# Reordering the joints of a three-layer transformer kernel on one core: branch weights by column pair, tile-by-tile norm into retention, separate banks, sparse attention's end

### What is the reference?

```python
# end of the first block
branch = einsum('bsnc,ncd->bsnd', ys, w_branch)        # 4 branches, 256 -> 1024 each
gates = sigmoid(gate_logit.reshape(bsz, seq, 4, 1024))
x = x + sum(gates * branch, axis=2) @ w_out
h = rms_norm(x, mlp_norm_g)
x = x + square(relu(h @ w_up)) @ w_down
x = rms_norm(x, final_norm_g)
# retention layer: 4 heads, dk = 256, dv = 512
normed = rms_norm_2(x, mix_norm_pre[0])
q, k, v, g = split(normed @ ret_w_in)                   # rotate_pairs on q and k
o = (q k^T * decay) v                                   # in chunks of 128 tokens
o = o * rsqrt(mean(o * o) + eps)
mixed = (o * silu(g)) @ ret_w_out
x = x + rms_norm_2(mixed, mix_norm_post[0])
normed = rms_norm_2(x, ffn_norm_pre[0])
x = x + rms_norm_2(swiglu_ffn(normed, ffn_w_in[0], ffn_w_out[0]), ffn_norm_post[0])
# sparse attention layer: shared K/V from x, three branches (compressed blocks, selected
# blocks, window), gated sum, @ nsa_w_out, post norm; then the second FFN as above
```

### What does the change do?

- The four branch weight chunks are laid out by column pair (all four branches in one chunk) and multiplied in that order, with eight banks in rotation; GpSimd makes eleven of the twelve gate additions instead of eight.
- From down to retention, the sum of squares is taken per half row as each half product ends, the two norms' scales are worked out together per 128-token tile, and each tile is scaled, transposed and split by itself. Retention's first head takes its values chunks first, token tile by token tile.
- The last retention head is transposed after the first chunk of the retention output product, not before it.
- The second column halves of the retention, FFN and sparse attention output products go to two `aux` banks.
- At the end of sparse attention some weight splits, a transpose and a copy change places.

Cut to its core:

```diff
+RET_AT = [dict(v=0, q=2, k=3, g=4)] + [dict(q=0, k=1, v=2, g=4)] * 3
...
-            return (aux[:, 4, :], aux[:, 5, :], acc[0][:, :], acc[1][:, :])[m % 4]
+            return (aux[:, m % 8 - 4, :] if m % 8 >= 4 else
+                    (aux[:, 4, :], aux[:, 5, :], acc[0][:, :], acc[1][:, :])[m % 4])
...
-        def product_w(pe, c, g, ah, al, k0, nk, total, ready=None, at=0, last=True, toks=(0, 1)):
+        def product_w(pe, c, g, ah, al, k0, nk, total, ready=None, at=0, last=True, toks=(0, 1), mid=None, second=False):
             c, g = (c if isinstance(c, At) else At(c)), (g if isinstance(g, At) else At(g))
             if 0 in toks:
                 take(pe, c)
             s = c.mod(SLOTS)
             for t in toks:
-                if k0 == 0:
+                if k0 == 0 and not second:
                     claim(pe, g + t)
-                out = acc[(g + t).mod(2)][:, :]
+                out = second_banks(t) if second else acc[(g + t).mod(2)][:, :]
                 tok = slice(t * P, (t + 1) * P)
                 for kk in range(nk):
                     k = k0 + kk
-                    if ready and t == 0:
+                    if ready and (t == 0 or toks == (1,)):
                         pe.wait_ge(*ready(k))
+                    if mid and kk == mid[0]:
+                        mid[1]()
                     cols = slice((at + kk) * WW, (at + kk + 1) * WW)
                     mm(out, ah[:, k, tok], wh[:, s, cols], start=(k == 0))
...
+        def second_banks(t):
+            return aux[:, 4 + t, :]
+        def wide_bank(g0, cg, t):
+            return second_banks(t) if cg else acc[(g0 + t) % 2][:, :]
...
                                                gains[:, slot, k:k + 1], hi[:, k, :].bitcast(F32),
                                                ALU.mult, ALU.subtract).then_inc(norm_lo, 1)
+        def tile_bank(t, k):
+            c0 = (k % 2) * SEQ + t * P
+            return aux[:, k // 2, c0:c0 + P]
+        def tile_pe(pe, m, n, t):
+            pe.wait_ge(xn_out, TT * m + t + 1)
+            for k in range(KT):
+                if t and k % 2 == 0:
+                    pe.wait_ge(tile_lo, 16 * n + k + 2)
+                tr = nc.tensor.transpose(tile_bank(t, k), xn[:, t, k * P:(k + 1) * P], ident[:])
+                if k % 2:
+                    tr.then_inc(tile_turned, 1)
+        def tile_act(act, m, n, t, ks, slot, dst):
+            for k in ks:
+                if k % 2 == 0:
+                    act.wait_ge(tile_turned, 8 * m + 4 * t + k // 2 + 1)
+                nc.scalar.activation(dst[:, k, t * P:(t + 1) * P], tile_bank(t, k), ACT.Copy, scale=gains[:, slot, k:k + 1]
+                                     ).then_inc(tile_hi, 1)
+        def tile_dve(dve, n, t, ks, slot, dst, hi):
+            for k in ks:
+                if k % 2 == 0:
+                    dve.wait_ge(tile_hi, 16 * n + KT * t + k + 2)
+                nc.vector.scalar_tensor_tensor(dst[:, k, t * P:(t + 1) * P], tile_bank(t, k), gains[:, slot, k:k + 1],
+                                               hi[:, k, t * P:(t + 1) * P].bitcast(F32), ALU.mult, ALU.subtract
+                                               ).then_inc(tile_lo, 1)
+        def tiled(n, t):
+            return lambda k: (tile_lo, 16 * n + KT * t + k + 1)
...
             g.tensor_tensor(small[:, 2, :], small[:, 0, :], mhalf[:], ALU.pow).then_inc(ro_r, 1)
-            for n in range(1, 3):
-                for j in range(4):
-                    pool.wait_ge(branch_out, 4 * n + j + 1)
-                    if n == 2:
-                        pool.wait_ge(mix_sum, j + 1)
+            for j in range(4):
+                for n in range(1, 4 if j < 3 else 3):
+                    pool.wait_ge(branch_out, 4 * j + n + 1)
+                    if n > 1:
+                        pool.wait_ge(mix_sum, 2 * j + n - 1)
                     a, b = gate[:, 2 * j:2 * j + 2, :], gate[:, n * KT + 2 * j:n * KT + 2 * j + 2, :]
-                    g.tensor_tensor(a, a, b, ALU.add).then_inc(mix_sum, 1)
+                    g.tensor_tensor(a, a, b, ALU.add).then_inc(mix_sum if n < 3 else mix_ready, 1)
...
-            norm_pool(pool, 2)
+            for t in range(TT):
+                pool.wait_ge(xg_sq, 2 * t + 2)
+                g.tensor_scalar(stat[:, t, 4:5], stat[:, t, 0:1], EPS, None, ALU.add).then_inc(rstd_step, 1)
+                rstd_steps[0] += 1
+                pool.wait_ge(rstd_step, rstd_steps[0])
+                g.tensor_scalar(stat[:, t, 5:6], stat[:, t, 4:5], EPS, None, ALU.mult).then_inc(rr_pow, 1)
+            for t in range(TT):
+                pool.wait_ge(rr_sum, t + 1)
+                g.tensor_tensor(stat[:, t, 7:8], stat[:, t, 6:7], mhalf[:, 0:1], ALU.pow).then_inc(rr_pow, 1)
+                g.tensor_tensor(rstd[:, t:t + 1], means[:, t:t + 1], mhalf[:, 0:1], ALU.pow).then_inc(rr_pow, 1)
...
             split_hi(act, START["down"] + 3)
             hid1_hi(At(15), 15, slice(30, 32))
-            for i in range(1, 16):
+            def down_squares(cg, t):
+                cols = slice(cg * WW, (cg + 1) * WW)
+                act.wait_ge(xg_out, 4 * cg + 2 * t + 2)
+                wait(act, xg_sq, 4 * cg + 2 * t)
+                a.activation(dsq[:], x[:, t, cols], ACT.Square, scale=D ** -0.5, accum_out=stat[:, t, 2 * cg:2 * cg + 1]
+                             ).then_inc(xg_sq, 1)
+                act.wait_ge(xg_sq, 4 * cg + 2 * t + 1)
+                a.activation(dsq[:], xg1[:, t, cols], ACT.Square, scale=D ** -0.5,
+                             accum_out=stat[:, t, 2 * cg + 1:2 * cg + 2]).then_inc(xg_sq, 1)
+            for i in range(1, 8):
                 split_hi(act, START["down"] + i + 3)
-            norm_act_squares(act, 2, x_after("down"))
-            norm(3, 0, 2, hh, lambda t: [(first_done, t + 1)])
+            for t in range(TT):
+                down_squares(0, t)
+            for i in range(8, 15):
+                split_hi(act, START["down"] + i + 3)
+            down_squares(1, 0)
+            tile_act(act, 0, 0, 0, range(0, 8), 2, hh)
+            down_squares(1, 1)
+            tile_act(act, 0, 0, 1, range(0, 8), 2, hh)
+            split_hi(act, START["ret"] + 2)
             def yt_out(h):
                 for kk in range(4):
...
                         wide_unit(act, name, cg, t)
-                        a.activation(junk[:, t, :], acc[(g0 + 2 * cg + t) % 2][:], ACT.Square, scale=D ** -0.5,
+                        a.activation(junk[:, t, :], wide_bank(g0, cg, t), ACT.Square, scale=D ** -0.5,
                                      accum_out=psums[:, t, cg:cg + 1]).then_inc(post_sq, 1)
...
-            for n in range(4):
-                for j in range(4):
-                    if j == 2 and n < 3:
-                        split_lo(dve, START["branch"] + n + 3)
-                    m = 4 * n + j
-                    if j < 3:
-                        dve.wait_ge(branch_done, 3 * n + j + 1)
+            for j in range(4):
+                for n in range(4):
+                    if n in (1, 3):
+                        split_lo_half(dve, START["branch"] + j + 3, n // 2)
+                    m = 4 * j + n
+                    if n < 3:
+                        dve.wait_ge(branch_done, 3 * j + n + 1)
                     else:
-                        dve.wait_ge(mm_done, START["branch"] + n + 1)
-                    if n == 0:
+                        dve.wait_ge(mm_done, START["branch"] + j + 1)
+                    if m == 0:
                         group_out(dve, GROUP["gates"] + 14)
                         group_out(dve, GROUP["gates"] + 15)
                     gg = gate[:, n * KT + 2 * j:n * KT + 2 * j + 2, :].rearrange("p k n -> p (k n)")
                     v.tensor_tensor(gg, gg, branch_bank(m), ALU.mult).then_inc(branch_out, 1)
-                    if n == 3:
-                        dve.wait_ge(mix_sum, 4 + j + 1)
-                        dve.wait_ge(branch_out, m + 1)
-                        aa = gate[:, 2 * j:2 * j + 2, :]
-                        v.tensor_tensor(aa, aa, gate[:, n * KT + 2 * j:n * KT + 2 * j + 2, :], ALU.add).then_inc(mix_ready, 1)
-                        if j:
-                            mix_lo(j - 1)
+                    if n == 1 and j:
+                        mix_lo(j - 1)
+            dve.wait_ge(mix_sum, 8)
+            dve.wait_ge(branch_out, 16)
+            v.tensor_tensor(gate[:, 6:8, :], gate[:, 6:8, :], gate[:, 3 * KT + 6:3 * KT + 8, :], ALU.add).then_inc(mix_ready, 1)
             mix_lo(3)
-            split_lo(dve, START["branch"] + 6)
             def add_to_x(name, per):
...
                     v.scalar_tensor_tensor(r1[:, s % 2, 1], rr, 0.0, rr, ALU.max, ALU.mult).then_inc(sq_ready, 1)
-            add_to_x("down", 8)
-            dve.wait_ge(rstd_ready, 3 * TT)
+            def down_part(cg, t):
+                cols = slice(cg * WW, (cg + 1) * WW)
+                g = GROUP["down"] + 2 * cg + t
+                wide_unit(dve, "down", cg, t)
```

(190 more changed lines are left out.)

32 lines of the change are left out of this document (16 added, 16 removed).

### What did one profiled run look like?

How to read it: one execution, slowest core, us unless ns; L and a number is a source line. 1 busy time by engine, 2 the same in 40 slices (tenths; PEclk the granted TensorE clock), 3 DMA queues, 4 the chain that set the end, 5 groups by cost and what they waited for, 6 DMA issues and landing times.

```text
span 1303.1 us, 19063 instructions
## 1 busy us (share of the span) xinstructions
PE 1225.7 (94%) x7404; PEld 1086.1 (83%) x7404; DVE 774.3 (59%) x946; ACT 598.7 (46%) x825; POOL 172.2 (13%) x175
## 2 busy tenths in 40 slices
PE   6999999998899999799998799999799987999997
PEld 6899999997788887788887688887699866888875
DVE  5744664457688544554445577763576855777642
ACT  6635654443444333354334444443476754544431
POOL 1000000013122200311010122220101101222200
PEclk9989989998899999899999899999899988999999
DMA  9343343544355555444354445554534234455530
GB/s 354 111 163 130 120 156 132 191 161 162 129 185 177 215 193 193 158 162 161 141 183 161 145 172 186 190 194 169 193 131 161 69 128 161 162 189 187 190 111 33
DMA packets 32002, 212.00 MB, mean 163 GB/s; under 512 B 4197, under 2 KB 4861, under 8 KB 7624
## 3 DMA queue, kind: packets, MB, share of 16 engines
q1 hardware_dynamic: 28936, 201.68, 43.4%
q0 software_dynamic: 2720, 9.26, 2.1%
q10 hardware_dynamic: 288, 0.23, 0.1%
HBM read 210.08 MB, written 1.07 MB: 162 GB/s over the span
## 4 chain that ended last, share of the span: by engine, by line
PE 83%; issue 6%; DVE 4%; ACT 4%; DMA 1%; POOL 1%; SPq 0%; DVEq 0%; POOLq 0%; ACTq 0%
PE acc L385 44%; PE acc L470 17%; PE acc L472 9%; PE aux L385 6%; PE acc L425 1%; PE acc L429 1%; PE acc L427 1%; DMA raw<-in_stream 1%; ACT wh L358 1%; PE aux L1993 1%; PE aux L524 1%; PE aux L2054 1%; DVE x L1464 1%; ACT ns L1025 1%; DVE wl L366 1%
## 5 line engine op out<-in xcount | busy, mean ns | idle before, releaser
L358 ACT ACTIVATE wh<-raw 128x2048 fp32r<-128x2048 f32 x190 | 364.2, 1917 | 311.3 <-PE acc L385 195.0
L366 DVE TENSOR_TENSOR wl<-raw,wh 128x2048 fp32r<-128x2048 f32 x130 | 298.0, 2294 | 288.2 <-ACT wh L358 288.0
L470 PE MATMUL acc<-hx,wh 128*128 128x512 f32 x960 | 338.3, 396 | 0.8 <-DVE hx L1375 0.8
L472 PE MATMUL acc<-hx,wl 128*128 128x256 f32 x960 | 270.4, 282 | 0.0
L385 PE MATMUL acc<-hx,wh 128*128 128x256 f32 x1280 | 240.7, 290 | 2.2 <-DVE hx L539 1.9
L470 PEld LDWEIGHTS acc<-hx,wh 128*128 128x128 f32 x960 | 181.5, 189 | 43.3 <-issue 1.9
L385 PEld LDWEIGHTS acc<-hx,wh 128*128 128x128 f32 x1280 | 206.1, 198 | 5.9 <-issue 2.9
L385 PE MATMUL acc<-hx,wl 128*128 128x256 f32 x640 | 184.4, 288 | 0.0
L472 PEld LDWEIGHTS acc<-hx,wl 128*128 128x128 f32 x960 | 183.2, 191 | 0.0
L373 DVE TENSOR_TENSOR wl<-raw,wh 128x1024 fp32r<-128x1024 f32 x120 | 154.0, 1283 | 36.2 <-ACT wh L358 36.2
L385 PEld LDWEIGHTS acc<-hx,wl 128*128 128x128 f32 x640 | 126.4, 198 | 0.0
(11 more groups left out here) (306 smaller groups left out, 1806.2 us busy)
## 6 DMA issues: line engine op xcount, KB each, us to landing
raw<-in_stream SPq DMA_DIRECT2D x190, 1024.0 KB, 4.8
bias_b<-in_bias POOLq DMA_DIRECT2D x7, 512.0 KB, 3.7
grow<-in_grows POOLq DMA_DIRECT2D x4, 512.0 KB, 4.5
nbias<-strip POOLq DMA_DIRECT2D x4, 512.0 KB, 4.3
x<-in_x SPq DMA_DIRECT2D x2, 512.0 KB, 4.1
y<-x SPq DMA_DIRECT2D x1, 1024.0 KB, 3.9
decay<-in_decay POOLq DMA_DIRECT2D x1, 512.0 KB, 3.9
growb<-in_grows POOLq DMA_DIRECT2D x1, 512.0 KB, 3.9
```

What stands on the lines that cost most here:

```text
L358: nc.scalar.activation(wh[:, s, :], raw[:, s, :], ACT.Copy).then_inc(hi_ready, 1)
L366: nc.vector.tensor_tensor(wl[:, s, :], raw[:, s, :], wh[:, s, :].bitcast(F32), ALU.subtract).then_inc(lo_ready, 1)
L470: nc.tensor.matmul(out[:, :], wh[:, s, cols], hx[:, k].rearrange("p a n -> p (a n)"), start=(k == 0), stop=False, skip_group_check=True)
L472: last = nc.tensor.matmul(out[:, 0:SEQ], wl[:, s, cols], hh[:, k, :], start=False, stop=(k == KT - 1), skip_group_check=True)
```

### What were the times without the change?

| | before |
|---|---|
| Median of 3 runs | 1305.91 us |
| Profiled execution | 1305.2 us, span 1303.1 us, mean granted clock 0.962 |
| PE busy | 1225.7 us (94%) |
| VectorE busy | 774.3 us (59%) |
| ScalarE busy | 598.7 us (46%) |
| GpSimd busy | 172.2 us (13%) |
| DMA | 212.00 MB, mean 163 GB/s |
| Chain that ended last | PE 83%, issue 6%, DVE 4%, ACT 4% |

### What was predicted before the run?

TensorE, busy for 94% of the span, sets the end, so only its waits at joints and the clock lost around them can be won. Five joints give 21.5 us, less 1.5 us makes 20 us: 1286 us, range 1277 to 1297.

### Faster or slower?

Change in run time: -2.4%.

The changed kernel took 1273.2 us (median of 4, 1271.44 to 1276.17) against 1304.33 us (median of 4); the ratio is 0.9757 with a 95% interval of 0.9724 to 0.9789. The forecast was 1286 us with a range from 1277 to 1297 us.

The account below looks back on a forecast made before the run.

Parts of the forecast that it names:

- the handover: Between down and retention: tile-by-tile handing over hides the first tile; some 3 us stay and 5 us go.
- the last head: Wait of 4.6 us for the last retention head, covered by a chunk of the next product: 4 us won.
- the banks: Second halves of the wide products no longer wait for their banks, 4.7 us in two places: 4.5 us won.
- the compressed products: End of sparse attention: wait of 4.4 us shrinks by about 3 us, a weight split moving behind the awaited copy.
- 2.7 us of clock: The 25 us after the wait before the output product run at clock 0.89, about 2.7 us lost.
- the branches: Before the output product: 3.4 us wait for the last gated column pair plus lost clock; 5 us won.
- the first head's values behind a weight split: Retention's first head: decay and values only half a chunk apart, behind a split in VectorE's queue; 1.5 us taken off.
- the risk named on the other side: GpSimd's eleven gate additions at 3.3 us each: output product 13 us late, retention gain lost, 1310 us; slower: 0.03.

### Why the direction was right and the gain was half as large again as forecast

**The main cause.** The kernel became 31 us faster because TensorE stands still 20.1 us less at the joints between its products and does the same work around them in 10.2 us less, at a higher granted clock. The largest joint is the one from down to retention. With the norms there put back in their old form, and everything else of the change kept, the kernel took 1283.88 us instead of 1273.2 us, and that stretch 143.09 us instead of 133.43 us. With the norms merged and worked by tile, but TensorE made to wait for both tiles, the stretch took 140.70 us: 7.3 of the 9.7 us come from multiplying one token tile while the other is being normalised, 2.4 us from the rest of the handover (the merged norms with their shorter chain, and the first head's new order).

**The other joints.** Each was undone alone, and each cost its own stretch its own gain: the last retention head's transposes in front of the output product again, 6.41 us; the wide products' second halves back in the two product banks, 2.30 and 2.62 us in the two FFNs; sparse attention's end in the old order, 3.59 us; the branch weights in the old order, 2.43 us. With the handover's 9.66 us that is 27.0 us, of 30.3 us by which these stretches shrank. The idle time came back in full, 20.3 us; of the busy time 6.7 us of the 10.2 us did.

**The right part.** The forecast named the joints, and the waits for the scaled rows, the last head, the banks and the compressed products shrank or went where it said. All idle time won at the joints is 20.1 us, which equals the forecast's whole sum by luck: that sum held up to 2.7 us of clock, so at least 17.3 us of waiting. Of the waiting, the handover was taken 3.9 us too low and the branches 2.3 us too high; the last head, the banks and sparse attention's end were each within 0.6 us.

**The step that failed: the clock was counted at one joint.** The forecast counted up to 2.7 us of lost clock after the branches and took all other joints at their wait alone. But the busy time of the same matmuls fell by 10.2 us over the joints, and these 7.5 us are most of the 10.3 us that the forecast missed there. Where the last head's wait of 4.6 us was put back, busy time grew by 1.8 us on top; at the handover it grew by 2.3 us (132.40 to 134.71 us) on top of 7.35 us of idle time. At the branches, the handover and the last head this is the joint's own: the traces of all eight kernels agree, with a clock of 0.94 to 0.98 over the stretch wherever TensorE has the wait (3.4 us, 8.1 or 5.8 us, and 4.6 us), and 1.00 wherever it has not. At the end of sparse attention and the second FFN's output product the old wait came back without a clock below that of the changed kernel, so there the lost clock is no fixed price of the wait. The trace before had the sign of it: every one of these stretches showed a granted clock below 1.00, 0.58 in the handover and 0.83 to 0.91 near the end of sparse attention.

**The handover was mis-sized by itself.** The forecast took 5 us for it, since the second tile's half of 5 to 6 us of VectorE and ScalarE work would follow the last product and leave 3 us. It measured 0.99 us of standing still: that work does follow the last product, but TensorE meanwhile has the first tile's products to multiply. A further 1.5 us was taken off for the first head's values behind a weight split; no such wait came, TensorE was busy for all of the 15.15 us from 547.00 to 562.15 us. Net 3.5 us forecast; 9.1 us measured, of which 7.36 us is idle time.

**The branches were over-sized, and for the wrong reason.** Of the 5 us forecast, the wait of 3.4 us was to be hidden. The idle time stayed (3.55 us before, 3.51 us after): 1.5 us for the low part of the gated sum and 1.9 us for the output product's banks replaced it. The chain of the kernel after shows why there is no slack. It runs in a ring of 7.04 us per column pair (one pair's second gate addition starts at 292.88 us, the next pair's at 299.92 us): two additions of 2.2 us on GpSimd, ScalarE's copy of 0.64 us, VectorE's low part of 1.1 us, which stands in VectorE's queue ahead of the next gate multiplication of 0.61 us, and so to GpSimd again. TensorE's products of one column pair take 5.76 us (two pieces of 2.88 us in the chain before). The second wait comes behind the ring's late end too: the last column pair's sum is followed by ScalarE's copy and its weight split of 1.91 us, then by two weight splits on VectorE (4.49 us), and only then does VectorE empty the bank. So the risk named on the other side, slow additions on GpSimd, did come, at 2.2 us and not 3.3 us, and took the wait's gain. The 3.3 us were no random worst case: in the kernel before the two additions of that length started during a whole weight split on VectorE, and in the new order seven of the eleven start during a half split. That this ring is what paces the loop is read from the chain; no run changed it alone. What was won, 2.4 us, is the clock of the output product: 0.88 over 24.86 us with the old order put back, 1.00 in the changed kernel.

**What stays open.** About 3.3 us of the joints' gain came back with no part, and it is busy time: 2.3 us at the end of sparse attention and 1.6 us at the second FFN's output product, less 0.6 us by which the handover cost more than it had gained. At both places the waits were back in full and the clock was not: behind the same wait of 2.4 us the second FFN's product ran at 0.97 in the kernel before and at 1.00 with the old banks put back. At the end of sparse attention the clock was 0.97 in the changed kernel and 1.00 in a kernel that differs from it only at the handover, with 1.6 us less busy time. So the clock varies by about this much between executions where that part of the program is the same. That this is all of the 3.3 us is not shown.

### What carries over to other kernels?

Where one engine sets the end, a joint costs its wait and often the slower clock behind it, so price both at every joint before adding up, the clock as a range: here it came back with three of the undone parts and not with the other two. When a norm stands between two products, split it by token tiles and let the first tile's products run while the second is normalised: the same work stays, and most of its latency leaves the chain. When additions are moved to a spare engine, ask whether its results feed back into another engine's queue, and what will run beside them: here hiding one wait brought two others of the same sum.

### What did the runs show of the hardware?

A short wait can have a tail. With the gated sum's wait of 3.4 us ahead of it, the output product of 96 matmuls took 24.86 us at a granted clock of 0.88; the 48 matmuls of its second half in the changed kernel took 11.17 us, which is 22.3 us for 96. There the idle time was as long, but in two waits of 1.5 and 1.9 us, and the clock stayed at 1.00. A wait of 2.4 us in front of the second FFN's output product was followed by a clock of 0.97 over that stretch in the kernel before (61.64 us busy) and of 1.00 in the changed kernel with the old banks put back (60.04 us). The granted clock is a mean over the stretch of its two levels, 1.2 and 2.4 GHz, and where it fell behind these waits TensorE had stood still. The Trainium skill, in "TensorE: Matmul & The Clock Gate", section "What's actually happening", says that the throttled state is the default and that activity releases it. The traces agree: 0.58 over the 12 us joint with 3.87 us of work, 1.00 in the 8.06 us that replaced it with 7.07 us of work.

In the changed kernel GpSimd's addition of 128x512 elements took 2.10 to 2.22 us when it started during a half weight split of VectorE (1.2 us) and 1.28 to 1.31 us otherwise. In the kernel before it took 3.29 and 3.34 us when it started during a whole split (2.3 us), 1.74 and 1.75 us during one of VectorE's own additions, and 1.28 to 1.29 us otherwise. In the nine cases with a split the addition ended 1.15 to 1.17 us after the split, as if it had hardly advanced while the split ran. Where an addition was already running, the split paid: one half split that began 0.4 us into an addition took 1.94 us, where the others took about 1.22 us. The Trainium skill, in "GPSIMD Engine Reference", section "Specifications", says that GpSimd shares its interfaces to the on-chip memory with VectorE and that the two contend when a VectorE instruction has two inputs there. The trace agrees: the split has two such inputs, and it is beside the splits that the additions took longest.

Executions of one kernel spread more than the parts differ: the changed kernel with the old branch order ran between 1268.93 and 1281.17 us. A part worth 2.4 us could be seen only in its stretch of the trace.
